# Turning normed rows, q, k and retention outputs by transposing DMA in place of TensorE

**Profiler page.** One profiled execution on the slowest core, in us unless ns is written; L12 is line 12 of the kernel. 1 busy time (PEld: TensorE's weight loads), 2 busy tenths in 40 slices (PEclk: granted clock), 3 DMA queues, 4 the chain that ended last, 5 costly groups with the idle time before them and its releaser, 6 DMA issues.

```text
span 2087.4 us, 29360 instructions; the slowest of 8 cores (2063.4 to 2087.4 us)
## 1 busy us (share of the span) xinstructions
PE 1981.6 (95%) x10630; PEld 937.6 (45%) x10630; DVE 1316.1 (63%) x2454; ACT 924.6 (44%) x1792; POOL 476.0 (23%) x1031
## 2 busy tenths in 40 slices
PE   3996989999999999999999999999999999999997
PEld 1452444444454444444444444444444444444443
DVE  5664876777766746568356665567366674567445
ACT  4464656335344445434444445334444344344323
POOL 3524310011242232212221132112321142111000
PEclk9997999999999999999999999999999999999999
DMA  8547468797544734445434553445335463435432
GB/s 259 173 143 237 151 197 254 234 289 245 205 161 166 255 130 147 164 164 204 164 128 145 190 198 132 162 164 220 146 112 181 138 227 137 164 119 192 141 130 104
DMA packets 109520, 368.95 MB, mean 177 GB/s; under 512 B 8904, under 2 KB 43552, under 8 KB 97216
## 3 DMA queue, kind: packets, MB, share of 16 engines
q1 hardware_dynamic: 109376, 367.08, 51.9%
HBM read 313.43 MB, written 53.62 MB: 176 GB/s over the span
## 4 chain that ended last, share of the span: by engine, by line
PE 82%; DMA 6%; DVE 5%; ACT 3%; issue 1%; SPq 1%; POOL 1%; POOLq 0%; DVEq 0%; ACTq 0%
PE pF L890 34%; PE pF L949 19%; PE pM L701 9%; PE pM L740 7%; PE pM L838 4%; DMA stg<-w_up 2%; PE pF L701 2%; PE pM L890 1%; PE pT L623 1%; PE pF L740 1%; PE pF L838 1%; SPq L375 1%; PE pT L646 1%; DMA kte<-w_gate 1%; PE pM L949 1%
## 5 line engine op out<-in xcount | busy, mean ns | idle before, releaser
L890 PE MATMUL pF<-hT,wug 128*128 128x512 bf16 x3840 | 865.3, 381 | 19.4 <-DVE wug L580 13.4
L890 PEld LDWEIGHTS pF<-hT,wug 128*128 128x128 bf16 x3840 | 372.2, 98 | 459.6 <-issue 15.3
L949 PE MATMUL pF<-wdn,act 128*128 128x512 bf16 x1840 | 420.8, 380 | 7.3 <-DVE act L901 5.5
L893 ACT ACTIVATE up_sb<-pF 128x512 f32<-128x512 f32 x240 | 142.7, 595 | 380.1 <-PE pF L890 375.6
L949 PEld LDWEIGHTS pF<-wdn,act 128*128 128x128 bf16 x1840 | 178.3, 98 | 222.0 <-issue 9.6
L896 DVE SCALAR_TENSOR_TENSOR acc<-up_sb,cvec,acc 128x512 f32<-128x512 f32 x256 | 191.1, 747 | 134.1 <-ACT acc L895 132.6
L901 DVE TENSOR_TENSOR act<-pF,gl 128x512 bf16<-128x512 f32 x229 | 157.8, 689 | 135.3 <-ACT gl L900 117.0
L894 POOL COPY halo_f<-up_sb 128x2 f32<-128x2 f32 x256 | 70.1, 274 | 660.5 <-ACT up_sb L893 659.9
L900 ACT ACTIVATE gl<-acc 128x512 bf16<-128x512 f32 x256 | 160.0, 626 | 129.1 <-DVE acc L898 128.3
L701 PE MATMUL pM<-slab,hT 128*128 128x512 bf16 x880 | 206.2, 383 | 5.4 <-ACT slab L575 3.8
L898 DVE SCALAR_TENSOR_TENSOR acc<-up_sb,cvec,acc 128x512 f32<-128x512 f32 x256 | 198.5, 776 | 4.8
(11 more groups left out here) (327 smaller groups left out, 2200.4 us busy)
## 6 DMA issues: line engine op xcount, KB each, us to landing
wug<-wug_s SPq DMA_DIRECT2D x208, 512.0 KB, 4.2
wdn<-wdn_s SPq DMA_DIRECT2D x28, 2048.0 KB, 8.4
slab<-slab_s SPq DMA_DIRECT2D x54, 1024.0 KB, 5.6
x_sb<-xp SPq DMA_DIRECT2D x32, 512.0 KB, 7.5
stg<-w_up SPq DMA_DIRECT2D x32, 512.0 KB, 7.1
wug_s<-wug SPq DMA_DIRECT2D x32, 512.0 KB, 8.3
yp<-x_sb SPq DMA_DIRECT2D x32, 512.0 KB, 8.4
slab_s<-slab SPq DMA_DIRECT2D x9, 1024.0 KB, 10.4
```

Source lines behind the costliest of these rows:

```text
L890: op("pe", [lambda e, k=k, u=u, pp=pp: e.matmul(pp[:, :nt], lhsT=wug[:, sl, u, k, :], rhs=hT[:, k, :nt], start=(k == 0), stop=(k == 7)) fo ...
L893: op("act", lambda e: e.activation(out=upv[:, 2:2 + nt], in_=PU[:, :nt], func=AF.Copy), [RU, RUP], [RUP], c_act(nt))
L949: op("pe", [lambda e, q=q, hs=hs, m=m, cols=cols, pd=pd: e.matmul(pd[:m, :], lhsT=al[q][0][:, cols], rhs=wdn[:, cs_[q] % 8, hs], start=(q ...
```

**Timings so far.**

- time, median of 3: 2089.79 us (2089.17 to 2096.75)
- profiled execution: time, span: 2089.24 us, 2087.4 us
- spans of the 8 cores: 2063.4 to 2087.4 us
- TensorE matmul busy: 1981.6 us, 95%
- VectorE busy: 1316.1 us, 63%
- ScalarE busy: 924.6 us, 44%
- GpSimd busy: 476.0 us, 23%
- DMA moved: 368.95 MB, mean 177 GB/s

**Task.**

```python
h = rms_norm(x, pre_mix_w)
p = h @ w_in                                  # columns q | k | v | g | B | C | hc, 512 each
q = rotary(q, pos); k = rotary(k, pos) * RET_DK ** -0.5
o, s_new = retention_chunkwise(q, k, v, s_ret)
o = rms_norm(o, ret_norm_w) * silu(g)
yc = bg * causal_dwconv(cg * hc, c_conv, conv_w)
x = x + rms_norm(concatenate([o, yc]) @ w_out, post_mix_w)
h2 = rms_norm(x, pre_ffn_w)
u = causal_dwconv(h2 @ w_up, c_ffn, ffn_conv_w)
f = (gelu(u) * (h2 @ w_gate)) @ w_down
x = x + rms_norm(f, post_ffn_w)
```

**Modification.**

`norm` (first norm of tiles 3 to 8, second norm of tiles 1 to 8) and `tr_to` (all full subtiles) issue one transposing DMA from ScalarE's queue, from SBUF to SBUF, in place of 8 or 4 TensorE transposes and the copy out of PSUM. The scheduler is given a cost for the new operation.

```diff
+C_TR_LAT = 2.4
+TR_RATE = 150e3
...
-            if o["dma_key"] is not None:
+            if o["dma_key"] is not None and o["dma_key"][0] == "tr":
+                free[e] = st + C_DMA_ISSUE
+                dma_t = max(dma_t, st) + o["nbytes"] / DMA_RATE
+                done[i] = st + C_TR_LAT + o["nbytes"] / TR_RATE
+            elif o["dma_key"] is not None:
...
+    def dma_tr(out, in_, reads, writes, nbytes):
+
+        P.add("act", lambda e: e.dma_start_transpose(out=out, in_=in_), reads, writes, cost=C_DMA_ISSUE, dma_key=("tr", writes[0]), nbytes=nbytes)
+
     def norm(tl, s, second=False):
...
+        if tl["t"] > 2 or (second and tl["t"]):
+            dma_tr(tl["hT"][:, :, s * 128:s * 128 + m], hb[:m, hbi, :], [("hb", hbi)], [tl["hk"][s]], 262144)
+            return
         op("pe", [lambda e, k=k: e.transpose(out=pT[:, k * 128: k * 128 + m], in_=hb[:m, hbi, k * 128:(k + 1) * 128], identity=ident[:m, :m]) for k in range(8)],
            [("hb", hbi), ("ident",)], [("pT",)], 8 * C_TR)
...
-    def tr_to(src_of, rsrc, dst, wk, m):
-        op("pe", [lambda e, h=h: e.transpose(out=pT[:, h * 128: h * 128 + m], in_=src_of(h), identity=ident[:m, :m]) for h in range(H)],
+    def tr_to(rows, rsrc, dst, wk, m):
+        if m == 128:
+            dma_tr(dst, rows, rsrc, [wk], 131072)
+            return
+        op("pe", [lambda e, h=h: e.transpose(out=pT[:, h * 128: h * 128 + m], in_=rows[:, h * 128:(h + 1) * 128], identity=ident[:m, :m]) for h in range(H)],
            rsrc + [("ident",)], [("pT",)], 4 * C_TR)
...
-                tr_to(lambda h: kd[:m, s, h * 128:(h + 1) * 128], [("kte", p, s)], B["kT"][:, :, cols], ("kT", p, s), m)
+                tr_to(kd[:m, s, :], [("kte", p, s)], B["kT"][:, :, cols], ("kT", p, s), m)
             else:
-                tr_to(lambda h: qrot[:m, rb, h * 128:(h + 1) * 128], [RQ0, RQ1], B["qT"][:, :, cols], ("qT", p, s), m)
+                tr_to(qrot[:m, rb, :], [RQ0, RQ1], B["qT"][:, :, cols], ("qT", p, s), m)
...
-        tr_to(lambda h: ret_b[:m, rbi, h * 128:(h + 1) * 128], [("ret_b", rbi, h) for h in range(H)], qT_[:, :, cols], ("qT", p, s), m)
+        tr_to(ret_b[:m, rbi, :], [("ret_b", rbi, h) for h in range(H)], qT_[:, :, cols], ("qT", p, s), m)
```

**Forecast.** The prediction took TensorE to bound the kernel from 950 to 1700 us: 2090 us, less 48 us for transposes removed, plus 15 us for waits, gave 2057 us, between 2035 and 2125.

**Effect.** New time over old: 1.0325, so slower.

The changed kernel took 2177.39 us (median of four runs, 2154.25 to 2223.61) against 2093.27 us for the kernel before: a ratio of 1.0325, 95% interval 1.0245 to 1.0405. Forecast was 2057 us; it became slower.

What follows compares the result with a forecast made beforehand.

Steps and rivals of the forecast that it cites:

- What TensorE is relieved of: On TensorE, which bounds the kernel: 832 transposes removed at about 58 ns each, saving 48 us.
- The time of a turn: On the DMA engines, 47 to 49% busy: 3 to 6 us a turn, where TensorE and a copy took about 1.5 us.
- The charge for waits: Over the seven later stages: 15 us for ScalarE or TensorE waiting where a turn is later than planned.
- The strongest way to the other side: Turns hold ScalarE or buffers 2 us beyond plan, half of 152 delays reach TensorE: 76 us, about 2133 us; slower 0.32.

**Why the prediction was wrong.**

**The main cause.** At the start of a later stage the loads of x, the stores of y and the weights fill the 16 DMA engines. The turns of the first norms (a turn is one transposing DMA, here about a thousand packets of some 250 bytes) run beside them, and of the four of each tile two land after 9 to 20 us instead of 2.7 (in tile 4 none). The fixed order counts on about 4 us, so TensorE stops: on the slowest core it waited 75.7 us for turned normed rows (`hT`) where it waited for none before, 59.2 us of that for first norms, with a low clock after the long waits. When only those 24 turns went back to TensorE the ratio to the kernel before fell from 1.0325 to 1.0064. When x and y were cut to 16 columns, with every turn still a DMA and the order of the engines the same, stages 3 to 6, which had gone from about 239 to between 245.5 and 248.3 us, took 232.6 to 232.9 us each. On the mean of the cores these four stages lost 32 us, stage 1 34 us (28 us came back with the first norms on TensorE) and stage 0 14 us.

**What TensorE is relieved of: right.** The forecast took 58 ns for a transpose, 832 of them, 48 us. A later stage has 112, which is 6.5 us; with x and y made small, the stages became 6.1 us shorter than before, with TensorE busy 249 of each 250 us.

**The time of a turn: the step that failed.** The forecast said 3 to 6 us, from loads and stores that land in 4.2 and 8.4 us on the median of the whole run, and from DMA engines 47 to 49% busy over 250 us. The typical turn kept to it (median 4.4 us for the normed rows). But the turns that mattered were issued into the bursts, and they took 9 to 20 us. The trace of the kernel before shows such a burst. This is the DMA row (tenths of the engines busy) from 960 to 985 us, in 40 slices of 0.6 us; a tile's first transposes run at 966.97:

```profile
DMA  9999999999999999998999621549500896300000
```

The engines are full for the first 14 us. A mean over 250 us hid this, and the change put its most urgent transfer there.

**The charge for waits: mis-sized.** 15 us were allowed for the later stages together, drawn from waits of 9.3 and 8.8 us that both lie in stage 0, and nothing for stage 0 itself, which lost 14 us. Measured over the cores' mean, waits and clock took back 34 us and the saving in stage 1, and 13 to 15 us in each of stages 3 to 6 (their lengths less those with small x and y). That they came as stops of the whole core, and not as small delays, is due to the order being fixed: with only the plan told 16 us for these turns, which gave another order, the waits for `hT` fell to 26.4 us and the ratio to 1.0138.

**The strongest way to the other side: wrongly summed, right in part.** The forecast's slower case had each of 152 turns hold ScalarE, or a buffer that it waits on, for 2 us beyond plan, and half of these delays reach TensorE. It added 76 us for them and came to 2133 us; 76 delays of 2 us are 152 us, so by its own terms it would be about 2209 us. That it came near the measured time is luck. ScalarE's queue is held 1.2 us by each turn, but with plain copies in place of the turns, which hold it 0.60 us, the ratio was 1.0315 all the same. Held buffers did stop TensorE, in few places and for longer. The rows for q and k (`qrot`) have two buffers, and GpSimd cannot refill one while a turn still reads it. In the kernel after, in stages 0 and 1 (start, length; in brackets the wait just before and what ended it):

```profile
51.21 0.67 POOL L733 TENSOR_TENSOR qrot<-tmpA 128x256 bf16<-128x256 bf16 x1 [11.13 <-DMA qT<-qrot]
...
56.09 1.04 PE L636 MATMUL pT<-ident,hb 128*128 128x128 bf16 x8 [9.26 <-DVE hb L631]
...
619.12 0.67 POOL L733 TENSOR_TENSOR qrot<-tmpA 128x256 bf16<-128x256 bf16 x1 [9.28 <-DMA qT<-qrot]
...
621.95 1.46 PE L717 MATMUL pM<-slab,hT 128*128 128x512 bf16 x3 [7.00 <-DVE tmpA L730]
```

GpSimd waited 11.13 and 9.28 us for a turn, and TensorE then stood 9.26 and 7.00 us behind it. In stages 3 to 6 neither the kernel after nor the one with small x and y had a stop of this kind. With the turns of tiles 1 and 2 and all first norms back on TensorE the stop in stage 0 was gone, and stage 0 had its old length.

**How the turns fall behind: in part argued.** With each turn made a plain copy of the same bytes in the same order, the kernel was as slow (1.0315 against 1.0325), so the transposing is not needed for the loss; with fewer bytes beside them the turns were early, so in stages 3 to 6 the sharing is the cause. The Trainium skill, "DMA: Bandwidth & Descriptors", section "Queues, rings and completion order", says that each DMA engine goes round between the queues it has work for and empties a whole packet of several descriptors from one before it switches. That would fit the turns' 245 bytes a packet against 3.4 KB on the other queue, if the profile's packets are of one kind with the page's, which no run here shows. None changed the packet size either, so how exactly the turns fall behind stays open.

**The rest.** With the first norms on TensorE the kernel was still no faster. Stage 0 was 14.6 us longer than before; putting tiles 1 and 2 back as well brought it to 538.1 us (538.3 before). In stages 2 to 6 of these two kernels the remaining turns brought between a loss of 2.6 and a saving of 4.5 us a stage, where 80 transposes are worth 4.6 us. Where TensorE waits there, it is partly for weights (13.2 us over the whole run against 3.1 us before, with the first norms alone put back), which share the DMA engines with the turns, and partly behind the held `qrot` buffers (9.0 us between 950 and 1700 us with tiles 1 and 2 put back as well). How much each turn delays the weights was not measured.

**What to carry to other kernels.**

A transfer that the next matmul needs is priced by what else is on the DMA engines in the microseconds when it is issued, so read the DMA row in a narrow window around that point, not the mean share. If work is moved to DMA in an engine-ordered program, give the plan the late time, or move only the turns whose consumers come much later. A late transfer also keeps the buffer that it reads, so count who waits to refill it. A tile that happens to miss the burst (here tile 4, a gain of 6.0 us) shows roughly what the change is worth without it.

**What the runs showed of the hardware.**

- A transposing DMA from ScalarE's queue holds that queue: 1.25 us for 128x1024 and 1.21 us for 128x512 in bf16, where a plain copy of the same bytes holds it 0.60 us. In the kernel after (count, min/median/max ns of the issue):

```profile
L615 ACTq DMA_TRANSPOSE hT<-hb x56: 1247/1249/11758, 228.8 to 1932.7; - x56
L615 ACTq DMA_TRANSPOSE qT<-qrot x28: 1205/1207/1988, 40.5 to 1788.8; - x28
```

  The longest issue, 11.76 us, fell into the burst of stage 1.
- Alone, a turn of 256 KB landed in 2.7 us and a plain copy in runs of 256 bytes in 2.8 us. The Trainium skill, "Advanced Engine Details and Errata", section "X-Bar Transpose (TRN2)", says that transposing DMAs are as fast as regular ones; this agrees. In a burst they were not alike: the core's DMA rate fell to 49 GB/s over 4 us with transposing DMAs in flight and stayed between 229 and 428 GB/s with plain copies (1007.5 to 1019 us), and the first turns of tiles 5 to 7 landed in 17.6 to 19.6 us against 13.3 to 14.2.
- Part of the traffic is late as well as the turns: loads of x landed in 10.4 us on the median where they took 7.5 us before, and stores of y in 9.3 against 8.4 us; loads of `wug` did not (4.0 against 4.2 us).
